# Turning the unrolled token-tile loops of an expert layer into loops on the chip, with one index buffer in place of two

## The chip, the cores and the metric

The kernel runs on one core of one Trainium2 chip. The metric is the device time of one execution in microseconds (us). Three executions of the kernel before took 5270.96, 5271.92 and 5281.02 us; the median is 5271.92 us.

## The reference

The reference is a backbone of two layers over 512 latent tokens and 256 context tokens, with a width of 1024, in float32. A layer has two halves. The first is a modulated norm, one input projection, four parallel head groups (latent attention, windowed attention, neighbourhood attention, retention) and an output projection. The second half, which the change is about, is a feed-forward part of 16384 experts with product keys:

```python
PEER_HEADS = 8
PEER_NKEYS = 128
PEER_EXPERTS = PEER_NKEYS * PEER_NKEYS
PEER_TOPK = 16
PEER_DKEY = 256
```

For each token and each of 8 heads, two sets of 128 key scores are cut to their 16 best, the 256 sums of these are cut to the 16 best again, and each winner names one expert. So a token has 8 x 16 = 128 experts. Expert e has two rows of 1024 numbers, u and v. The result of a token is the sum over its 128 experts of gate x gelu(x . u) x v, where the gates are a softmax over the 16 scores of a head.

## The kernel before

**Tiles and slots.** Tokens are worked on in tiles of 128, one token per partition. The first layer has 6 tiles (2 of context, 4 of latents), the second only the 4 latent ones. A tile has 128 slots (`SLOTS`): slot s is expert number s of each of its 128 tokens. For each slot POOL issues one gather (an indirect DMA) of 128 rows of 8 KB, u and v side by side, from the table `uv` into a ring of 11 places (`UVRING`) in SBUF.

**What happens to a slot.** DVE multiplies the u half with the token row and sums it (the "dot", line 1415, semaphore `dot`). ACT applies the gelu for two slots at a time (line 1069, `gel`). DVE writes a 128x128 diagonal matrix of gate x gelu (line 1407, `dg`). TensorE multiplies the diagonal with the v half into an accumulator in PSUM (line 782) and counts the slot up on `em`. POOL may gather into a ring place again once `em` says that the slot which used it is done (line 1516). Slots 0 to 6 of the next tile take the places of slots 121 to 127, and slots 7 to 10 those of slots 117 to 120.

**Choosing the next tile's experts.** While DVE works on tile i it also chooses the experts of tile i + 1, in 24 small pieces put between its dots: from slot 12 on, one piece after every fourth slot, three pieces for a head (`choose_keys` twice, `choose_pairs` once). A head thus spans 12 slots. Its last instruction (line 1352) writes 16 indices straight into one of two buffers, `istages[(i + 1) % 2]`, and counts `istg` up by one; POOL waits for `istg` once per head (line 1512). The two buffers take turns, since the gathers of tile i still read theirs.

**The end of a tile.** After the last dots, DVE writes the last two diagonals, waits until TensorE has finished slot 127, multiplies the accumulator with a table (line 1439), adds it to the stream `xs` (line 1442), copies the gates and the next token row (lines 1398 and 1399) and goes on.

**Order.** Everything here is written out by Python `for` loops: each engine's instructions for all tiles stand one behind the other, and each wait compares a semaphore with a constant. A helper, `Chain` (`link`), counts DVE's own steps on a semaphore, where an instruction needs the result of the one before it; `then_max` also counts up a second semaphore.

Of the kernel before, what the change touches and what calls it, by code (L numbers as in the profile page):

```python
# [108 lines left out]
class Chain:  # L109


    def __init__(self, eng, sem):
        self.eng, self.sem, self.n = eng, sem, 0

    def __call__(self, ins):
        self.n += 1
        ins.then_inc(self.sem, 1)
        self.eng.wait_ge(self.sem, self.n)

    def then_max(self, ins):  # L120

        self(ins)
        self.eng.sem_inc(self.own, 1)


# [20 lines left out]
def first_layer_counts():  # L146

    c = {}
    for value, names in (
        (TILES, "c0 c0r c1 c1r c4 c4e c5 c5d c5e ckn ckr cks kd qe qt rke rkt sqe sqt u vme vmm "  # L150
                "ge gx gr gv oc inner osq pfb rg rm ro ry rye ryt stg xa xf"),
        (2 + PH * (TILES - 1), "istg"),
        (2 * TILES, "op og xo"),
        (4, "c2 c2e c3 c3e"),
        (HEADS, "kn kne qd qdt"),
        (1, "cd cke ckq ckt dabs dex dln kr krc kre krr krt krz kte lg kd8 st"),
        (2 * HEADS, "dt dtm"),
        (2 * PH, "fq fqe fs fse"),
        (ADA_CHUNKS, "mps mrow"),
        (4 * HEADS, "nb"),  # L160
        (16 * 2, "nt rtab gt gt2"),
        (16 * 8, "small"),
        (TILES - CT, "rope rop2"),
        (CT + 7, "vne vnt"),
        (16 * ADA_CHUNKS // 2, "ms0 ms1 ab0 ab1"),
        (16 * PH, "sd0 sd1"),
        (16 * (TILES - 1), "sl"),
        (TILES * SLOTS, "dg em"),
        (TILES * SLOTS // BATCH, "dot gel"),
    ):  # L170
# [27 lines left out]
def build(nc, a, out):  # L198
    ctx = ExitStack()
    with ctx:  # L200
# [107 lines left out]
        gx = small[:, 5 * SLOTS:7 * SLOTS].rearrange("p (a b) -> p a b", b=SLOTS)  # L308
        istage_2 = small[:, 7 * SLOTS:8 * SLOTS].bitcast(U32)
        istages = (istage, istage_2)  # L310

# [19 lines left out]
        def _(sp):  # L331
# [36 lines left out]
            for L in range(LAYERS):  # L368
# [20 lines left out]
                for q in range(2):  # L389
                    sp.wait_ge(S(f"sd{q}"), B(f"sd{q}", L) + 16 * PH)  # L390
                for i in range(TILES - lo - 1):
                    sp.wait_ge(S("istg"), B("istg", L) + 2 + PH * i)
                    sp.dma_start(scn, scores_d[i + lo + 1]).then_inc(S("sl"), 16)
            for t in range(TILES - CT):
# [6 lines left out]
        def _(pe):  # L401
# [36 lines left out]
            for L in range(LAYERS):  # L438
# [337 lines left out]
                pe.wait_ge(S("fse"), B("fse", L) + 2 * PH)  # L776
                for i in range(len(tiles)):
                    pe.wait_ge(S("stg"), B("stg", L) + i + 1)
                    for s in range(SLOTS):
                        pe.wait_ge(S("dg"), B("dg", L) + SLOTS * i + s + 1)  # L780
                        for h in range(2):
                            m = pe.matmul(ps[:, h, :], dg[:, s % 8, :], uvr[:, s % UVRING, D + 512 * h:D + 512 * h + 512],  # L782
                                          start=(s == 0), stop=(s == SLOTS - 1))
                        m.then_inc(S("em"), 1)
# [3 lines left out]
        def _(act):  # L788
# [13 lines left out]
            for L in range(LAYERS):  # L802
# [270 lines left out]

                for i in range(len(tiles) - 1):
                    expert_gelus(i, True)
# [11 lines left out]
        def _(v):  # L1087
# [15 lines left out]
            for L in range(LAYERS):  # L1103
# [227 lines left out]

                def choose_pairs(top, out, h):

# [17 lines left out]
                    link(v.tensor_scalar(sel[:, 0, :], sel[:, 0, :], float(NKEYS), float(L * EXPERTS), ALU.mult, ALU.add))  # L1351
                    return v.tensor_tensor(out, sel[:, 0, :], sel[:, 1, :], ALU.add)

# [14 lines left out]
                for j in range(2 * PH):  # L1368
# [10 lines left out]
                    if j % 2:  # L1379
                        v.wait_ge(S("fse"), B("fse", L) + j + 1)  # L1380
                        choose_keys(lambda w: stage[:, w, lo * P:(lo + 1) * P], (0, 1))
                        last = choose_pairs(top_1, idxn_1[:, j // 2, :], j // 2)
                        link(last)

                link(v.tensor_copy(top, top_1))
                indices_out(idxn_1, early)
                v.wait_ge(S("istg"), B("istg", L) + 2)
                gates_ahead(0)
                if L < LAST:
# [4 lines left out]
                def tile_body(i, s, ahead, last_one=False):  # L1394
# [3 lines left out]
                    v.tensor_copy(gstage[:, :], gx[:, 0, :])  # L1398
                    v.tensor_copy(xt, h2[:, t, :]).then_inc(S("stg"), 1)
                    v.wait_ge(S("stg"), B("stg", L) + i + 1)  # L1400
# [8 lines left out]
                    for q in range(NQ):  # L1409
# [13 lines left out]
                        if ahead and (q - CHOOSE_FROM) % CHOOSE_EVERY == 0 and 0 <= h < PH and part == 2:  # L1423
                            last = choose_pairs(top, istages[(i + 1) % 2][:, h * TOPK:(h + 1) * TOPK], h)
                            last.then_inc(S("istg"), 1)
                            v.wait_ge(S("istg"), B("istg", L) + 2 + PH * i + h + 1)
                        if last_one and L < LAST and q == NQ // 2:
# [5 lines left out]
                        if ahead and q == GATES_AT + 1:  # L1433
                            gates_ahead(i + 1)
                    diagonals(NQ - 1)
                    v.wait_ge(S("em"), B("em", L) + SLOTS * i + SLOTS)
# [3 lines left out]
                    v.wait_ge(S("xa"), B("xa", L) + i + 1)  # L1440
                    xrow = xs[:, t, :]
                    v.tensor_tensor(xrow, xrow, gjunk, ALU.add).then_inc(S("xf"), 1)
                    v.wait_ge(S("xf"), B("xf", L) + i + 1)

                for i, t in enumerate(tiles[:-1]):
                    tile_body(i, 0 if t < CT else 1, True)
                tile_body(len(tiles) - 1, 1, False, last_one=True)
# [5 lines left out]
        def _(g):  # L1453
            for L in range(LAYERS):
# [50 lines left out]

                def gathers(i):
                    for s in range(SLOTS):
                        if i == 0 and s in (0, (PH - 1) * TOPK):
                            g.wait_ge(S("istg"), B("istg", L) + (1 if s == 0 else 2))
                            g.sem_inc(S("asked"), 1)  # L1510
                        if i and s % TOPK == 0:
                            g.wait_ge(S("istg"), B("istg", L) + 2 + PH * (i - 1) + s // TOPK + 1)
                            g.sem_inc(S("asked"), 1)
                        if s >= UVRING or i:
# [3 lines left out]
                        g.indirect_dma_start(uvr[:, s % UVRING, :], None, a["uv"],  # L1518
                                             bass.IndirectOffsetOnAxis(ap=istages[i % 2][:, s:s + 1], axis=0)).then_inc(S(f"uv{s % UVRING}"), 16)

                for i in range(TILES - lo):
                    gathers(i)

# [48 lines left out]
```

## Time and profile before

| what | value |
|---|---|
| median of three executions | 5271.92 us |
| the profiled execution | 5270.96 us, span 5269.2 us |
| mean granted TensorE clock | 0.884 of full speed |
| TensorE matmul busy | 4275.7 us (81%) |
| DVE busy | 3146.8 us (60%) |
| POOL busy | 1498.5 us (28%) |
| gathers of expert rows | 1280, on queue q0: 1347.13 MB of 1489.70 MB in all |
| instruction queues | q8 89 packets, 1.46 MB; q14 115 packets, 0.94 MB |
| expert stage of layer 1 | from about 1150 to 3155 us |
| expert stage of layer 2 | from about 3930 to 5255 us |

The span is the time from the first to the last instruction, so about 1.8 us lie around it. The share of an engine is an average over the span; the two expert stages together are some 63% of it. A row of the timeline gives start, duration, engine, line and operation, and in square brackets how long the engine stood idle before it and what ended that.

### The profile page before, as it was taken

How to read it: one execution, taken by the hardware profiler on the slowest of the kernel's cores; microseconds unless marked ns; L12 is line 12 of the kernel's file. 1: busy time of each engine (PE TensorE's matmuls, PEld its weight loads, DVE VectorE, ACT ScalarE, POOL GpSimd, SP SyncE). 2: the span in 40 equal slices, each digit the busy share in tenths (PEclk: the TensorE clock that was granted, in tenths of full speed). 3: DMA queues.
4: the chain of work that ended last, by engine and by line, in shares of the span. 5: the costliest groups of instructions: out<-in, count | busy, mean ns of one | idle time of the engine just before them, and what ended most of it. 6: DMA issues, size and time to landing. Idle time of an engine off the chain costs nothing.

```text
span 5269.2 us, 37538 instructions
## 1 busy us (share of the span) xinstructions
PE 4275.7 (81%) x11220; PEld 2065.7 (39%) x11220; DVE 3146.8 (60%) x8145; ACT 492.9 (9%) x1467; POOL 1498.5 (28%) x1376
## 2 busy tenths in 40 slices
PE   8999999987777777777777778999887777777777
PEld 1477635552323333232332225765442323233322
DVE  1052322348878788787886652523367878788665
ACT  1131110100000000000000001211100000000100
POOL 0000000004434444343444330000004444344443
PEclk9877698998898988988889997787798898988999
DMA  7100032349999999999999991011139999999998
GB/s 253 50 9 17 20 112 84 98 158 381 415 405 420 404 419 414 407 420 402 419 415 407 421 380 39 9 32 37 60 118 422 415 406 418 401 422 415 407 422 354
DMA packets 277772, 1489.70 MB, mean 283 GB/s; under 512 B 24152, under 2 KB 69848, under 8 KB 112704
## 3 DMA queue, kind: packets, MB, share of 16 engines
q0 software_dynamic: 185888, 1347.13, 62.1%
q1 hardware_dynamic: 66512, 114.85, 6.6%
q10 hardware_dynamic: 25168, 25.32, 1.4%
q8 instruction: 89, 1.46, 0.1%
q14 instruction: 115, 0.94, 0.0%
HBM read 1474.52 MB, written 12.68 MB: 282 GB/s over the span
## 4 chain that ended last, share of the span: by engine, by line
PE 44%; DMA 30%; DVE 13%; issue 10%; POOL 2%; ACT 1%; DVEq 0%; ACTq 0%; POOLq 0%; SPq 0%
DMA X<-in_uv_dram,hT 29%; PE ps L782 11%; PE ps L427 8%; PE ps L750 4%; PE ps L566 4%; PE ps L448 3%; PE ps L603 3%; POOL X L1518 2%; PE ps L578 2%; DVE hT L1407 1%; DVE X L1415 1%; PE ps L631 1%; DVE X L1349 1%; DVE X L1347 1%; DVE X L1350 1%
## 5 line engine op out<-in xcount | busy, mean ns | idle before, releaser
L782 PE MATMUL ps<-X,hT 128*128 128x512 f32 x5120 | 2468.0, 636 | 834.1 <-DVE hT L1407 833.1
L1518 POOL DMA_INDIRECT X<-in_uv_dram,hT x1280 | 1423.0, 1112 | 2387.6 <-PE ps L782 1628.4
L782 PEld LDWEIGHTS ps<-X,hT 128*128 128x128 f32 x5120 | 1007.1, 203 | 2294.5 <-issue 1239.9
L1415 DVE CUSTOM_DVE_ANT_0 X<-hT,X 128x1024 f32<-128x1024 f32 x1280 | 1541.6, 1224 | 608.8 <-DMA X<-in_uv_dram,hT 577.3
L1069 ACT ACTIVATE hT<-hT 128x2 f32<-128x2 f32 x640 | 130.1, 203 | 3068.2 <-DVE hT L1415 3068.1
L1407 DVE TENSOR_SCALAR hT<-ident,hT 128x128 f32<-128x128 f32 x1280 | 383.5, 344 | 1.5 <-ACT hT L1069 1.5
L427 PE MATMUL ps<-wring,hT 128*128 128x512 f32 (+2 forms) x736 | 308.4, 581 | 2.5 <-ACT yT L939 1.4
L750 PE MATMUL ps<-hT,wring 128*128 128x512 f32 x512 | 227.6, 598 | 2.2 <-ACT hT L860 2.2
L1488 POOL TENSOR_TENSOR X<-X 128x256 f32<-128x256 f32 x32 | 23.1, 724 | 702.4 <-DVE att L1202 692.6
L448 PE MATMUL ps<-wring,cT 128*2 128x512 f32 x384 | 181.7, 629 | 39.7 <-DMA wring<-in_ada_w_dram 19.1
L566 PE MATMUL ps<-X 64*128 64x256 f32 (+3 forms) x464 | 208.9, 597 | 3.7 <-ACT yT L939 1.4
L427 PEld LDWEIGHTS ps<-wring,hT 128*128 128x128 f32 x736 | 140.1, 195 | 166.1 <-issue 161.2
L603 PEld LDWEIGHTS ps<-X 128*128 128x128 f32 x1024 | 189.2, 277 | 0.1
L603 PE MATMUL ps<-X 128*128 128x64 f32 x1024 | 188.4, 352 | 0.0
L1198 DVE TENSOR_REDUCE att<-ps 128x1 f32<-128x512 f32 (+3 forms) x120 | 87.2, 727 | 145.1 <-PE ps L566 142.6
L427 PE MATMUL ps<-wring,yT 128*128 128x512 f32 x320 | 145.4, 616 | 8.3 <-DVE X L1289 3.5
L750 PEld LDWEIGHTS ps<-hT,wring 128*128 128x128 f32 x512 | 95.9, 192 | 112.2 <-issue 109.3
L566 PEld LDWEIGHTS ps<-X 64*128 64x128 f32 (+1 forms) x464 | 116.3, 279 | 48.8 <-issue 22.4
L1378 DVE COPY X<-ps 128x768 f32<-128x768 f32 (+1 forms) x32 | 26.4, 824 | 167.3 <-PE ps L762 167.1
L578 PE MATMUL ps<-ident,X 128*128 128x128 f32 x512 | 116.1, 371 | 7.3 <-ACT X L951 7.2
L1415 DVE DVE_READ_ACCUMULATOR2_ANT hT<- 128x1 f32 x1280 | 106.0, 83 | 0.0
L448 PEld LDWEIGHTS ps<-wring,cT 128*2 128x2 f32 x384 | 32.2, 88 | 182.6 <-issue 177.2
(239 smaller groups left out, 2754.9 us busy)
## 6 DMA issues: line engine op xcount, KB each, us to landing
wring<-in_ada_w_dram SPq DMA_DIRECT2D x48, 1024.0 KB, 5.1
wring<-in_w_in_dram SPq DMA_DIRECT2D x24, 1024.0 KB, 5.2
X<-in_uv_dram,hT POOLq DMA_INDIRECT x1280
wring<-in_peer_wq_dram SPq DMA_DIRECT2D x16, 1024.0 KB, 5.6
wring<-in_w_out_dram SPq DMA_DIRECT2D x8, 1024.0 KB, 5.0
X<-scores SPq DMA_DIRECT2D x8, 1024.0 KB, 9.6
X<-mods ACTq DMA_DIRECT2D x12, 512.0 KB, 9.0
scores<-X ACTq DMA_DIRECT2D x16, 384.0 KB
```

The source lines that it names most:

```text
L427: m = pe.matmul(ps[:, t, c0:CH], hT_or_y[0][:, k, t * P:(t + 1) * P], wring[:, g % WRING, kk, c0:CH], start=(k == 0), stop=(k == KD - 1))
L448: m = pe.matmul(ps[0:2, 6 + c % 2, :], cT[:, k, :], wsl(g, k, 0, CH), start=(k == 0), stop=False)
L566: m = pe.matmul(ps[:, 2 * (i % 2) + at // 512, at % 512:at % 512 + c], q, k[:, first + done:first + done + c], start=True, stop=True)
L578: m = pe.transpose(ps[:, 4 + b // 4, (b % 4) * P:(b % 4 + 1) * P], pr[:, i % 2, b * P:(b + 1) * P], ident[:, :])
L603: m = pe.matmul(ps[:, 6 + i % 2, 0:HD], pT[:, i % 2, b * P:(b + 1) * P], v, start=(b == 0), stop=(b == len(rows) - 1))
L750: m = pe.matmul(ps[:, 2 * (j % 2), :], by_columns(g)[:, k, c0:c0 + P], hT[:, k, NCTX:TOK], start=(k == 0), stop=(k == KD - 1))
L782: m = pe.matmul(ps[:, h, :], dg[:, s % 8, :], uvr[:, s % UVRING, D + 512 * h:D + 512 * h + 512], start=(s == 0), stop=(s == SLOTS - 1))
L1069: nc.scalar.activation(agel[:, q * BATCH:(q + 1) * BATCH], adot[:, q * BATCH:(q + 1) * BATCH], ACT.Gelu).then_inc(S("gel"), 1)
L1198: link(v.reduce_max(att[:, 0, c:c + 1], flat[:, 0:w], AX))
L1407: v.tensor_scalar(dg[:, s_ % 8, :], ident[:, :], agel[:, s_:s_ + 1], gstage[:, s_:s_ + 1], ALU.mult, ALU.mult).then_inc(S("dg"), 1)
L1415: m = v.tensor_tensor_reduce(uvr[:, s_ % UVRING, 0:D], xt, uvr[:, s_ % UVRING, 0:D], 1.0, 0.0, ALU.mult, ALU.add, adot[:, s_:s_ + 1])
L1518: g.indirect_dma_start(uvr[:, s % UVRING, :], None, a["uv"], bass.IndirectOffsetOnAxis(ap=istages[i % 2][:, s:s + 1], axis=0)).then_inc(S( ...
```

## The change

Four things change together.

- On SyncE, TensorE, ScalarE, DVE and POOL the loop over tiles becomes a loop on the chip (`Fori`): the body stands once in the program, and a branch leads back. Waits in a body compare a semaphore with a register that is computed from the loop's counter. The first tile's gathers on POOL and the last tile on ScalarE and DVE stay outside the loops; DVE has two loops in the first layer (tiles 0 and 1, and 2 to 4).
- Since a body can't name a buffer that changes with the turn, the two index buffers become one (`istage`). `choose_pairs` writes its 16 indices as float into `idxn`, and one cast of all 128 (`indices_out(idxn)`) fills `istage` behind the last dots and the diagonals of slots 124 and 125, ahead of those of 126 and 127.
- POOL waits for `istg` once per tile, ahead of the tile's first gather, in place of once per head.
- The load of the next key scores on SyncE waits for a new semaphore `topk`, which DVE counts up when the last head is chosen.

```diff
     def __call__(self, ins):
         self.n += 1
         ins.then_inc(self.sem, 1)
-        self.eng.wait_ge(self.sem, self.n)
+        self.eng.wait_ge(self.sem, self.turns + self.n)
...
+    def loop(self, first, end, per):
+        before = self.n
+        with self.eng.Fori(first, end) as i:
+            self.turns = (i - first) * per
+            yield i
+        assert self.n == before + per, self.n - before
+        self.turns, self.n = 0, before + per * (end - first)
...
-        istage_2 = small[:, 7 * SLOTS:8 * SLOTS].bitcast(U32)
-        istages = (istage, istage_2)
+        idxn = small[:, 7 * SLOTS:8 * SLOTS].rearrange("p (h k) -> p h k", k=TOPK)
...
-                for i in range(TILES - lo - 1):
-                    sp.wait_ge(S("istg"), B("istg", L) + 2 + PH * i)
-                    sp.dma_start(scn, scores_d[i + lo + 1]).then_inc(S("sl"), 16)
+                with sp.Fori(0, TILES - lo - 1) as i:
+                    sp.wait_ge(S("topk"), B("topk", L) + i + 1)
+                    sp.dma_start(scn, scores_d[bass.ds(i + lo + 1, 1)].rearrange("t p j n -> p (t j) n")).then_inc(S("sl"), 16)
...
-                for i in range(len(tiles)):
+                with pe.Fori(0, len(tiles)) as i:
...
-                for i in range(len(tiles) - 1):
+                with act.Fori(0, len(tiles) - 1) as i:
                     expert_gelus(i, True)
...
-                    return v.tensor_tensor(out, sel[:, 0, :], sel[:, 1, :], ALU.add)
+                    return v.tensor_tensor(idxn[:, h, :], sel[:, 0, :], sel[:, 1, :], ALU.add)
...
-                            last = choose_pairs(top, istages[(i + 1) % 2][:, h * TOPK:(h + 1) * TOPK], h)
-                            last.then_inc(S("istg"), 1)
-                            v.wait_ge(S("istg"), B("istg", L) + 2 + PH * i + h + 1)
+                            last = choose_pairs(top, idxn, h)
+                            if h < PH - 1:
+                                link.then_max(last)
+                            else:
+                                last.then_inc(S("topk"), 1)
+                                v.wait_ge(S("topk"), B("topk", L) + i + 2)
...
+                    if ahead:
+                        indices_out(idxn)
                     diagonals(NQ - 1)
...
-                for i, t in enumerate(tiles[:-1]):
-                    tile_body(i, 0 if t < CT else 1, True)
+                if lo == 0:
+                    for i in link.loop(0, CT, CHOOSE_STEPS * PH + 2):
+                        tile_body(i, 0, True)
+                for i in link.loop(CT - lo, len(tiles) - 1, CHOOSE_STEPS * PH + 2):
+                    tile_body(i, 1, True)
...
-                def gathers(i):
+                def gathers(i, first):
+                    g.wait_ge(S("istg"), B("istg", L) + (1 if first else i + 2))
+                    g.sem_inc(S("asked"), 1)
...
-                        if i and s % TOPK == 0:
-                            g.wait_ge(S("istg"), B("istg", L) + 2 + PH * (i - 1) + s // TOPK + 1)
-                            g.sem_inc(S("asked"), 1)
...
-                for i in range(TILES - lo):
-                    gathers(i)
+                gathers(0, True)
+                with g.Fori(1, TILES - lo) as i:
+                    gathers(i, False)
```

**DVE at the end of a tile, before.** From the diagonals of the slots 124 and 125 on (`ps` is the accumulator, `hT` holds diagonals, gates, indices and token row, `X` the ring):

```order
L1407 TENSOR_SCALAR hT<-ident,hT 128x128 [waits em,gel]
L1407 TENSOR_SCALAR hT<-ident,hT 128x128 [waits em]
L1407 TENSOR_SCALAR hT<-ident,hT 128x128 [waits em,gel]
L1407 TENSOR_SCALAR hT<-ident,hT 128x128 [waits em]
L1439 TENSOR_TENSOR hT<-ps,hT 128x1024 [waits gt2,em]
L1442 TENSOR_TENSOR xs<-xs,hT 128x1024 [waits xa]
L1398 COPY hT<-hT 128x128 [waits xf]
L1399 COPY hT<-yT 128x1024
```

**The same place in the change,** from the second diagonal of slots 124 and 125 to the branch:

```order
L1416 TENSOR_SCALAR hT<-ident,hT 128x128 [waits em]
L1373 CAST hT<-hT 128x128
L1412 REGISTER_ALU
L1415 REGISTER_ALU [waits gel]
L1416 TENSOR_SCALAR hT<-ident,hT 128x128 [waits em]
L1415 REGISTER_ALU
L1416 TENSOR_SCALAR hT<-ident,hT 128x128 [waits em]
L1450 REGISTER_ALU
L1453 TENSOR_TENSOR hT<-ps,hT 128x1024 [waits gt2,em]
L1456 REGISTER_ALU [waits xa]
L1456 TENSOR_TENSOR xs<-xs,hT 128x1024
L128 REGISTER_ALU [waits xf]
```

The cast of the 128 indices (L1373) is new between the two pairs of diagonals, each wait has an instruction that computes its register, and a compare-and-branch follows behind the last row.

**POOL at the start of a tile's gathers, before** (every row is a gather into the ring `X`):

```order
L1518 DMA X<-in_uv_dram,hT 128x2048 [waits em] x15
L1518 DMA X<-in_uv_dram,hT 128x2048 [waits istg,em]
L1518 DMA X<-in_uv_dram,hT 128x2048 [waits em] x15
L1518 DMA X<-in_uv_dram,hT 128x2048 [waits istg,em]
L1518 DMA X<-in_uv_dram,hT 128x2048 [waits em] x15
```

**The same place in the change:**

```order
L1538 UNCONDITIONAL_BRANCH
L1538 ISA
L1532 ISA [waits istg]
L1534 DMA X<-in_uv_dram,hT 128x2048 [waits em]
L1532 REGISTER_ALU
L1534 DMA X<-in_uv_dram,hT 128x2048 [waits em]
```

The wait for the indices stands once at the head of the body; in both kernels no gather can pass the one ahead of it. On DVE, in a head's last piece, the end of `choose_pairs` before:

```order
L1349 TENSOR_TENSOR X<-X 128x256 [waits dve]
L1350 TENSOR_REDUCE X<-X 128x16 [waits dve]
L1351 TENSOR_SCALAR X<-X 128x16 [waits dve]
L1352 TENSOR_TENSOR hT<-X 128x16 [waits dve]
L1415 ISA X,hT<-hT,X 128x1024 [waits uv2,istg]
```

and in the change:

```order
L1357 TENSOR_TENSOR X<-X 128x256 [waits dve]
L118 REGISTER_ALU
L1358 TENSOR_REDUCE X<-X 128x16 [waits dve]
L118 REGISTER_ALU
L1359 TENSOR_SCALAR X<-X 128x16 [waits dve]
L118 REGISTER_ALU
L1360 TENSOR_TENSOR hT<-X 128x16 [waits dve]
L118 REGISTER_ALU
L1423 REGISTER_ALU [waits dve]
L1424 ISA X,hT<-hT,X 128x1024 [waits uv0]
```

The work is the same, with one register instruction more for each wait. DVE has 616 rows of this kind for a tile before, and 1018 in the loop's body, of which 393 are register instructions; TensorE has one more for each slot, POOL one for each gather, ScalarE one for each gelu.

## Rows read from the trace of the kernel before

**Rows 1.** The page: granted clock, DMA share and GB/s in 40 slices of the span.

```profile
PEclk9877698998898988988889997787798898988999
DMA  7100032349999999999999991011139999999998
GB/s 253 50 9 17 20 112 84 98 158 381 415 405 420 404 419 414 407 420 402 419 415 407 421 380 39 9 32 37 60 118 422 415 406 418 401 422 415 407 422 354
```

**Rows 2.** Waits of DVE in 1540:1780 (waiter <- awaited: us in total, times, longest).

```profile
DVE X L1415 <- DMA X<-in_uv_dram,hT: 17.9, 16, 2.2
DVE X L1415 <- DVE X L1329: 2.8, 15, 0.2
```

**Rows 3.** Timeline of DVE, four dots late in the second tile.

```profile
1818.12 1.23 DVE L1415 CUSTOM_DVE_ANT_0 X<-hT,X 128x1024 f32<-128x1024 f32 x1 [1.25 <-DMA X<-in_uv_dram,hT]
1820.62 1.22 DVE L1415 CUSTOM_DVE_ANT_0 X<-hT,X 128x1024 f32<-128x1024 f32 x1 [0.75 <-DMA X<-in_uv_dram,hT]
1823.11 1.23 DVE L1415 CUSTOM_DVE_ANT_0 X<-hT,X 128x1024 f32<-128x1024 f32 x1 [1.26 <-DMA X<-in_uv_dram,hT]
1825.59 1.23 DVE L1415 CUSTOM_DVE_ANT_0 X<-hT,X 128x1024 f32<-128x1024 f32 x1 [0.73 <-DMA X<-in_uv_dram,hT]
```

**Rows 4.** Timeline of POOL from gather 127 of tile 0 on.

```profile
1489.55 0.95 POOL L1518 DMA_INDIRECT X<-in_uv_dram,hT  x1 [2.30 <-PE ps L782]
1502.17 0.96 POOL L1518 DMA_INDIRECT X<-in_uv_dram,hT  x1 [11.68 <-PE ps L782]
1505.43 0.95 POOL L1518 DMA_INDIRECT X<-in_uv_dram,hT  x1 [2.30 <-PE ps L782]
1507.15 0.95 POOL L1518 DMA_INDIRECT X<-in_uv_dram,hT  x1 [0.77 <-PE ps L782]
```

**Rows 5.** Windows at the same place: engines' busy us, PEclk, DMA share, GB/s.

```profile
1496.00:1500.00 4.00, 2.74 (x7) 1.14 (x7) 2.98 (x6) 0.20 (x1) 0.00 (x0) 1.00 1.01 420
1501.00:1504.00 3.00, 1.73 (x4) 0.68 (x4) 2.20 (x5) 0.20 (x1) 0.96 (x1) 1.00 0.31 82
1504.00:1507.00 3.00, 2.34 (x6) 0.76 (x4) 1.75 (x3) 0.00 (x0) 0.95 (x1) 1.00 0.84 325
1507.00:1510.00 3.00, 2.42 (x6) 1.22 (x7) 1.30 (x6) 0.20 (x1) 0.95 (x1) 1.00 0.99 336
1510.00:1513.00 3.00, 3.00 (x8) 1.33 (x8) 0.00 (x0) 0.00 (x0) 1.85 (x2) 1.00 0.99 333
1513.00:1516.00 3.00, 1.72 (x4) 0.41 (x3) 1.23 (x1) 0.00 (x0) 1.46 (x3) 1.00 0.95 325
```

**Rows 6.** The chain that ended last, in 1486:1520 (start us, us, what).

```profile
1489.55 16.46 DMA X<-in_uv_dram,hT
...
1507.58 7.15 PE ps L782 x16
...
1518.14 1.23 DVE X L1415
```

**Rows 7.** Timeline of DVE: diagonals 124 to 127, then dot 7 of the next tile.

```profile
1507.18 1.11 DVE L1407 TENSOR_SCALAR hT<-ident,hT 128x128 f32<-128x128 f32 x4
...
1528.45 1.22 DVE L1415 CUSTOM_DVE_ANT_0 X<-hT,X 128x1024 f32<-128x1024 f32 x1 [1.18 <-DMA X<-in_uv_dram,hT]
```

**Rows 8.** Timeline: a cast of indices on DVE, and the gather that waits for it.

```profile
1152.78 0.22 DVE L1365 CAST hT<-X 128x112 uint32<-128x112 f32 x1 [0.32 <-PE ps L769]
1153.89 1.04 POOL L1518 DMA_INDIRECT X<-in_uv_dram,hT  x1 [320.95 <-DVE hT L1365]
```

**Rows 9.** Timeline of POOL: first gather of the tiles 4 and 5.

```profile
2494.20 0.97 POOL L1518 DMA_INDIRECT X<-in_uv_dram,hT  x1 [11.30 <-PE ps L782]
2818.89 0.96 POOL L1518 DMA_INDIRECT X<-in_uv_dram,hT  x1 [10.71 <-PE ps L782]
```

**Rows 10.** DMA queues in 2500:2823 (packets, MB, share of 16 engines).

```profile
q0 software_dynamic: 18356, 133.73, 100.5%
q8 instruction: 4, 0.07, 0.1%
q14 instruction: 9, 0.07, 0.1%
```

**Rows 11.** Timeline of DVE: dots 103 and 104 of tile 4.

```profile
2764.41 1.23 DVE L1415 CUSTOM_DVE_ANT_0 X<-hT,X 128x1024 f32<-128x1024 f32 x1
2767.90 1.23 DVE L1415 CUSTOM_DVE_ANT_0 X<-hT,X 128x1024 f32<-128x1024 f32 x1 [2.26 <-DMA X<-in_uv_dram,hT]
```

**Rows 12.** Timeline of DVE inside `choose_pairs`.

```profile
1625.03 0.42 DVE L1335 TENSOR_TENSOR X<-X 128x256 f32<-128x256 f32 x1
1625.59 0.43 DVE L1338 MAX8 hT<-X 128x8 f32<-128x256 f32 x1
...
1628.83 0.42 DVE L1347 TENSOR_TENSOR X<-X,iota 128x256 f32<-128x256 f32 x1
1629.29 0.42 DVE L1349 TENSOR_TENSOR X<-X 128x256 f32<-128x256 f32 x1
```

More of the change, by code:

```diff
@@ L112, in __init__ @@
     def __init__(self, eng, sem):
-        self.eng, self.sem, self.n = eng, sem, 0
+        self.eng, self.sem, self.n, self.turns = eng, sem, 0, 0
     def __call__(self, ins):
@@ L150, in first_layer_counts @@
         (TILES, "c0 c0r c1 c1r c4 c4e c5 c5d c5e ckn ckr cks kd qe qt rke rkt sqe sqt u vme vmm "
-                "ge gx gr gv oc inner osq pfb rg rm ro ry rye ryt stg xa xf"),
-        (2 + PH * (TILES - 1), "istg"),
+                "ge gx gr gv oc inner osq pfb rg rm ro ry rye ryt topk stg xa xf"),
+        (TILES + 1, "istg"),
         (2 * TILES, "op og xo"),
@@ L1330, in choose_keys, with choose_pairs @@
                     link.then_max(m)
-                def choose_pairs(top, out, h):
+                def choose_pairs(top, idxn, h):
                     v.tensor_copy(i12f, i12)
@@ L1381, in _ @@
                         choose_keys(lambda w: stage[:, w, lo * P:(lo + 1) * P], (0, 1))
-                        last = choose_pairs(top_1, idxn_1[:, j // 2, :], j // 2)
+                        last = choose_pairs(top_1, idxn_1, j // 2)
                         link(last)
@@ L1387, in _ @@
                 v.wait_ge(S("istg"), B("istg", L) + 2)
+                v.sem_inc(S("topk"), 1)
                 gates_ahead(0)
@@ L1398, in tile_body @@
                     v.tensor_copy(gstage[:, :], gx[:, 0, :])
-                    v.tensor_copy(xt, h2[:, t, :]).then_inc(S("stg"), 1)
+                    v.tensor_copy(xt, h2[:, bass.ds(t, 1), :].rearrange("p a b -> p (a b)")).then_inc(S("stg"), 1)
                     v.wait_ge(S("stg"), B("stg", L) + i + 1)
@@ L1440, in tile_body @@
                     v.wait_ge(S("xa"), B("xa", L) + i + 1)
-                    xrow = xs[:, t, :]
+                    xrow = xs[:, bass.ds(t, 1), :].rearrange("p a b -> p (a b)")
                     v.tensor_tensor(xrow, xrow, gjunk, ALU.add).then_inc(S("xf"), 1)
                     v.wait_ge(S("xf"), B("xf", L) + i + 1)
-                for i, t in enumerate(tiles[:-1]):
-                    tile_body(i, 0 if t < CT else 1, True)
+                if lo == 0:
[3 more added lines that the diff above has]
+                    tile_body(i, 1, True)
                 tile_body(len(tiles) - 1, 1, False, last_one=True)
@@ L1504, in _ @@
                     g.tensor_tensor(o[:, 0:GW], o[:, 0:GW], o[:, GW:2 * GW], ALU.add).then_inc(S("ry"), 1)
-                def gathers(i):
+                def gathers(i, first):
+                    g.wait_ge(S("istg"), B("istg", L) + (1 if first else i + 2))
+                    g.sem_inc(S("asked"), 1)
                     for s in range(SLOTS):
-                        if i == 0 and s in (0, (PH - 1) * TOPK):
-                            g.wait_ge(S("istg"), B("istg", L) + (1 if s == 0 else 2))
+                        if first and s == (PH - 1) * TOPK:
+                            g.wait_ge(S("istg"), B("istg", L) + 2)
                             g.sem_inc(S("asked"), 1)
-                        if i and s % TOPK == 0:
-                            g.wait_ge(S("istg"), B("istg", L) + 2 + PH * (i - 1) + s // TOPK + 1)
-                            g.sem_inc(S("asked"), 1)
-                        if s >= UVRING or i:
+                        if s >= UVRING or not first:
                             used = s - UVRING if s >= UVRING else s + UVRING * (slot_uses(s) - 1) - SLOTS
@@ L1518, in gathers @@
                         g.indirect_dma_start(uvr[:, s % UVRING, :], None, a["uv"],
-                                             bass.IndirectOffsetOnAxis(ap=istages[i % 2][:, s:s + 1], axis=0)).then_inc(S(f"uv{s % UVRING}"), 16)
-                for i in range(TILES - lo):
-                    gathers(i)
+                                             bass.IndirectOffsetOnAxis(ap=istage[:, s:s + 1], axis=0)).then_inc(S(f"uv{s % UVRING}"), 16)
+                gathers(0, True)
+                with g.Fori(1, TILES - lo) as i:
+                    gathers(i, False)
 _KERNEL_OUT = "out_0_dram"
```

## The prediction, as put on record before the changed kernel ran

> **What bounds the kernel now.** I read the slices of the page first. In the expert stages of the two layers the 16 DMA engines are full, slice after slice at 400 to 420 GB/s [rows 1]. So the transfer of the expert rows is the suspect there, and elsewhere the change moves nothing: outside the two stages I put it at 0.
>
> Next come DVE's waits in the middle of a tile. In 240 us DVE stands still 17.9 us for gathers, 16 times [rows 2]. It keeps up, with about 2.2 us to spare per head (240 us hold eight heads of 12 slots). Late in a tile, with no choosing left, each dot waits for its gather, and the dots start 2.49 us apart (1818.12 to 1825.59 is 7.47 us for three) [rows 3]. That is the DMA engines' pace, 1.05 MB in 2.49 us or 421 GB/s, what the stretch ahead of a tile's end shows too (420) [rows 5]. A tile is 128 x 2.49 = 318.7 us of pure transfer; its first gathers start 2818.89 - 2494.20 = 324.7 us apart [rows 9]. The stage is bound by DMA, with 6.0 us lost in this tile.
>
> Then the seam between two tiles. Gather 127 is issued at 1489.55 and POOL then stands still for 11.68 us, since gather 0 of the next tile needs the place of slot 121 [rows 4]. So DMA already runs dry today: 82 GB/s in 1501:1504, and 325 to 336 in the 12 us behind it [rows 5].
>
> **The change part by part.**
>
> *Indices only at the end of the tile.* Today gather 0 is issued at 1502.17, about four slots ahead of the last dot. In the change it waits for a cast behind the last dots. Gather 127 lands at 1489.55 + 16.46 = 1506.01 [rows 6]; the diagonals behind the last dots start at 1507.18, four in 1.11 us, and the cast stands behind the first two of them, at about 1507.8 [rows 7]. A cast of 112 indices takes 0.22 us, and the gather that waits for it starts 0.89 us after its end [rows 8]; I add 0.1 us for the second wait (istg, then em) and its register. Gather 0 is issued at 1507.8 + 0.2 + 0.9 + 0.1 = 1509.0, that is 6.8 us later.
>
> Not all of this is lost. Today the gathers behind gather 0 are held by TensorE, which frees places at its own pace (2.30 and 0.77 us of idle time on POOL [rows 4]); the rates of 1504:1516 against 421 mean 12 x (1 - 330/421) = 2.6 us of holes. In the change TensorE has freed slots 121 to 123 by then and works the last four off in 7.15 us [rows 6], 1.8 us each, which is faster than the 2.49 us of a gather, so these holes close. Check by dot 7 of the next tile, which today waits for its gather until 1528.45 [rows 7]: 26.28 us after the first issue, of which 7 x 2.49 = 17.4 is transfer and 2.6 holes, so an issue needs 6.25 us to its landing on an empty queue. In the change dot 7 gets its data at 1509.0 + 6.25 + 17.4 = 1532.7. The seam costs 4.2 us more.
>
> DVE's own tail at the seam (wait for TensorE, two tensor operations, two copies) ends with the first dot at 1518.14 [rows 6], by when gather 0 has landed (1515.3) and gather 1 lands soon. It grows by the cast of 0.2 us, some register instructions and the branch. Gather 11 needs slot 0's place back. It lands no earlier than 1532.7 + 4 x 2.49 = 1542.7, so its issue may come as late as 1536.4, and slot 0 is done some 10 us after the first dot. So some 7 us more of tail are hidden; if that cover goes, each us beyond it counts once per seam.
>
> There are 8 seams (5 in layer 1, 3 in layer 2). 8 x 4.2 = 34 us. Bounds: if none of today's holes close, 8 x 6.8 = 54; if the first issue is only 5.5 later and all holes close, 8 x 2.9 = 23.
>
> *More instructions on DVE.* DVE's body has 1018 rows against 616 today, a factor of 1.65. Semaphore instructions stand in neither count, and the change has fewer of them, since a register instruction carries the wait; with them I put the factor at about 1.4, an estimate. Instructions are fetched by the same DMA engines: q14 shows 9 packets in a tile [rows 10]. Such a packet is nothing in bytes, but dot 104 of tile 4 starts 3.49 us after dot 103 and not 2.49, with 2.26 us of waiting for its gather [rows 11]: a gather lands when its slowest engine is done, and one engine was late by 1 us. Of the 6.0 us lost in tile 4, 2.6 are the holes at the seam, as worked out above, so 3.4 are three or four such fetches. With 1.4 to 1.65 times the instructions they grow by 1.4 to 2.2. I take +2.0 us a tile, for the eight tiles that loop: +16 us. Bounds: 0, if the delay is not DVE's fetches, and 1 us for each of three more packets a tile, +24.
>
> The Trainium skill, Advanced Engine Details and Errata, section ISA Cache, gives each engine 32 KB for instructions, 128 KB on TensorE, in lines of 16 KB. With instructions of 64 bytes (Perfetto Trace Analysis, Per-instruction lifecycle) DVE's body is at least 65 KB and would be fetched anew in each turn, whereas TensorE's would stay. The trace has smaller packets on q14, 0.94 MB in 115. If instead DVE's body stayed too, the second rival below is what follows.
>
> *Register instructions.* In a head DVE gets 42 of them: 23 for its own chain, 6 for `gel`, 12 for `em`, 1 for the ring. No row shows one. From below: 0, if they run while the engine is busy with the instruction ahead; the cheap operations of a head still take 0.17 to 0.43 us each. From above: a step behind `then_max`, where a semaphore instruction stands between, starts 0.14 us after the one ahead ends (1625.45 to 1625.59), and one behind a plain `link` 0.04 us (1629.25 to 1629.29) [rows 12]; so 0.10 us for an instruction of the sequencer that blocks, 4.2 us a head. Against that stand 2.2 us to spare. I take 0 on the path, as the case nearest to most of them: the waits ahead of dots and diagonals are met long before, and dots take 1.2 us each. On POOL and ACT there is room anyway (POOL issues a gather each 1.7 us at worst, TensorE has 7 us for four slots).
>
> *The rest.* The load of the next scores is released at the same point as before. The float indices cost one `then_max` step per head (0.1 us, hidden like the others). Fewer fetches for TensorE (4 packets of q8 a tile [rows 10]) give back nothing that I can see in the landings: 0, at most 1 us a tile.
>
> Sum, against the profiled execution of 5270.96 us, 1 us below the median: 34 + 16 = 50, so 5321 us, 1.0% slower.
>
> **Rivals.** *A: DVE becomes the bound in the choosing stretch.* If each register instruction costs 0.1 us there, a head takes 4.2 - 2.2 = 2.0 us longer. 8 heads x 8 tiles x 2.0 = 128 us, plus the seams' 34: about 5433 (the fetches then hide). It decides from 0.052 us each; at 0.07 it is 0.7 us a head, 45 us, 5350. For it: the margin is only 7%. Against it: DVE's steps are long against a sequencer's.
>
> *B: loops take the fetches out, and the kernel gets faster.* If bodies stay in instruction memory, the 3.4 us a tile go, and the 2 us that TensorE's and ScalarE's fetches may hide behind them with it: 8 x 5.4 = 43 us gained against the 23 that the seams cost at least, 5251. It decides where the fetches save more than the seam costs. For it: fetches visibly delay gathers [rows 11]. Against it: the DVE body grows to 1018 rows.
>
> *C: no change.* The seam costs only its lower bound of 2.9 us, and the fetches of bodies that stay give back as much: 8 x (2.9 - 2.9) = 0, 5271.
>
> *D: the branch back stalls.* If DVE's first instructions behind the branch come 12 us late rather than under 7, each seam costs 5 us more: 40, 5365.
>
> **How the numbers follow.** The forecast has 0.62, with a range of its own of 5294 (seam 23, fetches 0) to 5350. A has 0.17, D 0.08, B 0.05, C 0.08. Below 5290 lie B and C, and above 5410 the strong form of A, 0.1 or a little more; the range of 5290 to 5410 leaves about that out. A measurement of this kernel tells changes of more than 0.2%, 10.5 us. Faster by more: 0.05 (B). Within: 0.08 (C). Slower by more: 0.87.
>
> **What would show it.** The seam: gather 0 of a tile issued about 3 us behind the landing of gather 127, POOL idle some 18 to 19 us ahead of it in place of 10 to 12, and released by DVE's cast, not by TensorE; a hole in the GB/s of some 9 us, then 420 at once. The fetches: fewer packets on q8, 11 to 13 on q14 in a tile, and tiles of about 331 us from first issue to first issue. A would show as waits of DVE for gathers going to nothing in the choosing stretch, with GB/s below 410 there, and gaps inside `choose_pairs` of more than 0.04 us; D as a long gap ahead of the copy at the start of a tile. The forecast is wrong if tiles get shorter than today's 324.7 us, or if POOL's first gather is not what starts late.

## The result: 1.7% slower, and the profile after

The change takes 5363.73 us (median of four executions, 5359.59 to 5372.27) against 5273.09 us (four, 5270.96 to 5281.02). Three further executions of it took 5357.05, 5357.49 and 5368.82. The ratio is 1.0168, with a 95% interval of 1.0153 to 1.0183. It is slower by 90.6 us; the forecast was 50 slower, at 5321.

The page of the changed kernel first: the slices, and the two queues that carry instructions (packets, MB, share of 16 engines). The kernel before has 37538 instructions on its page.

```profile
span 5364.2 us, 43150 instructions
...
GB/s 256 41 9 24 12 110 90 100 169 416 408 388 408 382 421 406 382 411 376 414 406 383 422 376 38 9 32 36 69 132 417 407 390 407 383 412 405 391 422 349
...
q8 instruction: 58, 0.95, 0.1%
q14 instruction: 165, 1.35, 0.1%
```

The stages are still full of transfer, but every second or third slice now falls to 376 to 391 GB/s, where [rows 1] has 400 and more nearly throughout. Queue q8, which I take for TensorE's, carries 31 packets fewer than before. Queue q14, whose packets grow with the instructions of DVE and of POOL (experiments 3 and 6), carries 50 more.

The seam between tiles 0 and 1, as [rows 4] shows it before. The timeline of POOL, from gather 127 on:

```profile
1496.19 0.95 POOL L1534 DMA_INDIRECT X<-in_uv_dram,hT  x1 [2.30 <-PE ps L790]
1514.56 0.95 POOL L1534 DMA_INDIRECT X<-in_uv_dram,hT  x1 [17.42 <-DVE hT L1373]
```

The timeline of DVE at the same place: the last dot, two diagonals, the cast, two diagonals, the two tensor operations, and the first copy of the next turn.

```profile
1511.69 1.23 DVE L1424 CUSTOM_DVE_ANT_0 X<-hT,X 128x1024 f32<-128x1024 f32 x1 [1.23 <-DMA X<-in_uv_dram,hT]
1512.84 0.08 DVE L1424 DVE_READ_ACCUMULATOR2_ANT hT<- 128x1 f32 x1
1512.84 0.60 DVE L1416 TENSOR_SCALAR hT<-ident,hT 128x128 f32<-128x128 f32 x2
1513.36 0.22 DVE L1373 CAST hT<-hT 128x128 uint32<-128x128 f32 x1
1513.49 0.59 DVE L1416 TENSOR_SCALAR hT<-ident,hT 128x128 f32<-128x128 f32 x2
1520.41 1.22 DVE L1453 TENSOR_TENSOR hT<-ps,hT 128x1024 f32<-128x1024 f32 x1 [6.33 <-PE ps L790]
1521.76 1.22 DVE L1456 TENSOR_TENSOR xs<-xs,hT 128x1024 f32 x1
1528.71 0.23 DVE L1407 COPY hT<-hT 128x128 f32<-128x128 f32 x1 [5.72 <-issue]
```

And the windows there (busy us of each engine, granted clock, DMA share, GB/s), which answer to [rows 5]:

```profile
1503.00:1507.00 4.00, 3.65 (x8) 1.44 (x8) 2.02 (x7) 0.20 (x1) 0.00 (x0) 1.00 0.81 336
1507.00:1509.00 2.00, 0.73 (x3) 0.45 (x3) 1.51 (x4) 0.20 (x1) 0.00 (x0) 1.00 0.06 25
1509.50:1511.50 2.00, 2.00 (x6) 0.76 (x4) 0.96 (x2) 0.00 (x0) 0.00 (x0) 1.00 0.05 20
1511.20:1516.00 4.80, 3.57 (x9) 1.32 (x8) 2.40 (x7) 1.49 (x2) 1.14 (x2) 1.00 0.00 0
1518.00:1521.00 3.00, 2.38 (x6) 0.76 (x4) 0.59 (x1) 0.00 (x0) 2.09 (x4) 1.00 0.98 404
```

Three things are to be seen. Gather 0 is now released by the cast, 1514.56 - 1511.69 = 2.9 us behind the landing of gather 127, and no longer 3.8 us ahead of it: 6.7 us later. DMA has a hole from 1507 to about 1516, in two parts. In its first part, the last stretch ahead of the landing, 1507 to 1511.2, the share is 0.06 and 0.05, which is 1 engine of 16 (0.0625): **one engine finishes gather 127 some 4 us behind all others**, and the dot waits for it. In its second part, 1511.2 to 1516, no engine moves anything. The first part was there before in a smaller form, the share of 0.31 in 1501:1504 of [rows 5]; the second was not. The emptiest whole microsecond of that seam, in the kernel before, still has one or two engines at work:

```profile
1502.00:1503.00 1.00, 0.36 (x1) 0.30 (x2) 0.84 (x4) 0.20 (x1) 0.83 (x1) 1.00 0.12 49
```

The same holds at every seam: the kernel before has no moment there at which all 16 engines stand still, and the change has one of 5.0 us at each of the eight, 40 us in all.

Last, the first gather of the tiles 4 and 5, as in [rows 9], and the instruction queue between them.

```profile
2538.31 0.94 POOL L1534 DMA_INDIRECT X<-in_uv_dram,hT  x1 [20.41 <-DVE hT L1373]
...
2875.82 0.94 POOL L1534 DMA_INDIRECT X<-in_uv_dram,hT  x1 [18.44 <-DVE hT L1373]
```

```profile
q14 instruction: 17, 0.14, 0.1%
```

The tile takes 337.5 us in place of 324.7. It has 17 packets on q14 where [rows 10] has 9, and none on q8, where there were 4.

### The profile page after: what moved, and what is told of

The parts are those of the page before. It is cut to its first block, busy times and chain, and to the rows that moved or that the text cites. A ratio compares the mean times of both kernels' runs of the same rounds, so it can differ in the third digit from the quotient of the medians.

```text
span 5364.2 us, 43150 instructions
## 1 busy us (share of the span) xinstructions
PE 4287.8 (80%) x11220; PEld 2071.5 (39%) x11220; DVE 3150.7 (59%) x8153; ACT 500.3 (9%) x1473; POOL 1467.7 (27%) x1376
## 3 DMA queue, kind: packets, MB, share of 16 engines
q14 instruction: 165, 1.35, 0.1%
## 4 chain that ended last, share of the span: by engine, by line
PE 42%; DMA 31%; DVE 13%; issue 10%; POOL 2%; ACT 1%; DVEq 0%; POOLq 0%; ACTq 0%; SPq 0%
DMA X<-in_uv_dram,hT 30%; PE ps L790 10%; PE ps L435 8%; PE ps L758 4%; PE ps L574 4%; PE ps L611 3%; PE ps L456 3%; POOL X L1534 2%; PE ps L586 2%; DVE X L1424 2%; DVE hT L1416 1%; PE ps L639 1%; DVE X L1357 1%; DVE X L1355 1%; DVE X L1358 1%
## 5 line engine op out<-in xcount | busy, mean ns | idle before, releaser
L1534 POOL DMA_INDIRECT X<-in_uv_dram,hT x1280 | 1392.3, 1088 | 2502.7 <-PE ps L790 1601.7
L959 ACT ACTIVATE X<-ps,att 128x512 f32<-128x512 f32 (+3 forms) x120 | 85.1, 709 | 196.2 <-DVE att L1210 196.2
```

Of the source, the lines that this page charges most:

```text
L1534: g.indirect_dma_start(uvr[:, s % UVRING, :], None, a["uv"], bass.IndirectOffsetOnAxis(ap=istage[:, s:s + 1], axis=0)).then_inc(S(f"uv{s % ...
```

## The experiments

The theory after the first look has two terms: the seam, where the late cast lets the queue run dry, and the fetches of DVE's longer instruction stream, each of which makes one engine, and so a gather, 1 us late. The rivals are that one term is the whole, that branches or register instructions cost time on DVE itself, and that the other engines' loops cost something.

**1. Everything written out, one buffer.** The change with Python loops in place of all `Fori` (two of the places are shown; `link.loop` and ScalarE's loop become Python loops too):

```diff
-                with pe.Fori(0, len(tiles)) as i:
+                for i in range(len(tiles)):
...
-                with g.Fori(1, TILES - lo) as i:
+                for i in range(1, TILES - lo):
```

> All loops written out again by Python as in the kernel before; the single index buffer, the cast at the end of the tile and one wait of POOL per tile stay. Theory (two terms, seam and fetches): the seam alone. Gather 0 of a tile is again issued 2.9 us behind the landing of gather 127, the queue runs dry, and each of 8 seams costs 4.4 to 5 us: 35 to 40 us over the kernel before, so about 5310. Tiles have as many instruction packets on q14 as before (8 or 9). Rival (the seam is the whole change, the loops cost nothing): about 5360, the time of the change. Rival (loops are the whole): 5272.

Measured: 5317.65 us against 5275.05, ratio 1.0074 (1.0058 to 1.0091), 42.6 us slower. The timeline of POOL, first gathers of tiles 4 and 5:

```profile
2518.74 0.95 POOL L1532 DMA_INDIRECT X<-in_uv_dram,hT  x1 [17.83 <-DVE hT L1371]
...
2848.17 0.95 POOL L1532 DMA_INDIRECT X<-in_uv_dram,hT  x1 [17.37 <-DVE hT L1371]
```

POOL again waits 17 us for the cast, and the tile takes 329.4 us, 4.7 more than in [rows 9]. The windows at the first seam have the same stretch without any transfer:

```profile
1506.10:1510.80 4.70, 3.48 (x9) 1.33 (x8) 2.40 (x7) 0.20 (x1) 1.21 (x2) 1.00 0.00 0
```

At the eight seams these stretches, of 4.4 to 4.9 us each, add up to 38 us. The seam is real and about half of the loss, 5.3 us for each of the eight, and nearly all of it is time in which no engine transfers. The tile of the change is 8.1 us longer still: that is the other half, and it comes with the loops.

**2. The cast in two parts, loops kept.** Seven heads' indices are cast when the gathers that read them have landed, behind the dots of slots 112 and 113 (`EARLY_CAST` is 56), the last head's at the end:

```diff
+                        if ahead and q == EARLY_CAST:
+                            indices_out(idxn, 0, early)
...
-                        indices_out(idxn)
+                        indices_out(idxn, early)
...
-                        if first and s == (PH - 1) * TOPK:
-                            g.wait_ge(S("istg"), B("istg", L) + 2)
+                        if s == (PH - 1) * TOPK:
+                            g.wait_ge(S("istg"), B("istg", L) + (2 if first else 2 * i + 2))
```

> The change with its loops and its single buffer, but the cast in two parts: indices of heads 0 to 6 are cast behind the dots of slots 112 and 113, when the gathers that read them have landed, those of head 7 at the end of the tile; POOL waits for the second part only ahead of slot 112. So gather 0 is released by TensorE again, some 3.8 us ahead of the landing of gather 127. Theory (two terms): the seam's term goes, the fetches stay: 35 to 45 us less than the change, 5320 to 5328; q14 stays at 15 to 17 packets a tile. Rival (the stall of DVE behind the branch back, 5.6 us in some seams, is what costs): no gain, 5360, as DVE's tail stays.

Measured: 5330.85 us, ratio 1.0105 (1.0088 to 1.0122). The change had 1.0168, so 0.63% of the time, some 33 us, come back, a little under what was expected; 56 us stay. The page has the same 165 packets on q14 as the change. So a single buffer need not cost the whole seam.

The 56 us that stay hold more than fetches, however. At three seams (behind tiles 2, 3 and 4) gather 0 still comes late, 13.4 to 14.3 us of POOL's idle time in place of 10.7, and all engines stand still for 0.7 us. And where DVE's loop branches back, DVE now starts the next tile late, TensorE frees slot 0 late, and POOL waits for it so long that the 11 gathers in flight run out. The timelines of DVE and POOL behind the seam of tiles 2 and 3, and a window there:

```profile
2193.59 0.23 DVE L1408 COPY hT<-hT 128x128 f32<-128x128 f32 x1 [5.60 <-issue]
2198.51 1.22 DVE L1425 CUSTOM_DVE_ANT_0 X<-hT,X 128x1024 f32<-128x1024 f32 x1 [4.08 <-issue]
2207.94 1.65 POOL L1537 DMA_INDIRECT X<-in_uv_dram,hT  x1 [15.37 <-PE ps L791]
```

```profile
2209.00:2210.00 1.00, 1.00 (x4) 0.41 (x3) 1.00 (x3) 0.03 (x1) 0.69 (x2) 1.00 0.00 0
```

Gather 11 is issued 33.4 us behind gather 0 here, and a second hole opens, at the end of which all engines stand still for 1.5 us. The seam of tiles 3 and 4 shows the same, with 1.9 us, and the three other branches back a smaller hole. So the stall of the branch, hidden in the change by its late gather 0, comes out when gather 0 is early. What it costs here was not measured by itself, and the 56 us are no price for the fetches alone.

**3. The kernel before with more sequencer work on DVE** (`PADS` is 7), no branch and no register:

```diff
+                        if q % 8 != 7:
+                            for _ in range(PADS):
+                                v.sem_inc(S("pad"), 1)
                         for s_ in range(q * BATCH, (q + 1) * BATCH):
```

> The kernel before, written out and with two buffers, plus 392 increments of an unused semaphore per tile on DVE (7 ahead of each of 56 of the 64 pairs of diagonals), instructions that only DVE's sequencer works on; as many as the change adds register instructions. No branch, no register. Theory (fetches): three more packets on q14 a tile, each making one gather land 1 us later: 10 tiles x 3 = 30 us, about 5302, with 11 or 12 packets a tile. Rival (loops cost by branches and registers, not by length): 5272. Rival (sequencer work slows DVE): DVE's waits for gathers fall to nothing and the time rises by over 60 us.

Measured: 5307.63 us, ratio 1.0062 (1.0045 to 1.0079), 32.6 us slower. The page:

```profile
span 5305.6 us, 40938 instructions
...
q14 instruction: 142, 1.16, 0.1%
```

27 packets more than the 115 before, and 1.2 us for each. The page has 3400 instructions more and not 3920: the first increment of a group carries a wait that needed a semaphore instruction of its own before. That is 126 instructions for a packet. The length of DVE's stream costs by itself.

**4. DVE written out, all other engines looped** (`link.loop` with a Python `for`).

> The change with DVE alone written out again; TensorE, ScalarE, SyncE and POOL keep their loops, the single buffer and the late cast stay. Theory (fetches of DVE's longer stream): the same as with everything written out, within 5 us, so about 5310, since the other engines' loops neither cost nor give. Rival (the other engines' loops cost, POOL's register instruction ahead of each gather above all): nearer to 5360.

Measured: 5317.20 us, ratio 1.0074 (1.0058 to 1.0091), the same as the first experiment's. The page:

```profile
span 5318.0 us, 40427 instructions
...
q8 instruction: 58, 0.95, 0.1%
q14 instruction: 133, 1.09, 0.1%
```

The loops of TensorE, ScalarE, POOL and SyncE cost nothing and give nothing, though they take 31 packets off q8 and put 18 more on q14. It is DVE's loop that costs: 5363.73 - 5317.20 = 46.5 us. (The two were timed against different executions of the kernel before; by the ratios it is 50 us, and their intervals allow some 38 to 61.)

**5. Fewer instructions on DVE.** The kernel before without a counter that nobody waits for:

```diff
     def then_max(self, ins):
         self(ins)
-        self.eng.sem_inc(self.own, 1)
```

> The kernel before without the increments of max_steps, a semaphore that nobody waits for: 12 sequencer instructions per head less on DVE, 96 a tile. Theory (fetches of DVE's stream): three quarters of a packet less a tile, 10 tiles, 1.0 to 1.2 us each: 7 to 9 us faster, 5266. Rival (padding only cost because it held up DVE's sequencer): no change, 5274.

Measured: 5268.52 us against 5274.69, ratio 0.9988 (0.9979 to 0.9997), 6.2 us faster, with 6 packets fewer:

```profile
q14 instruction: 109, 0.89, 0.0%
```

**6. More instructions on POOL,** three increments behind each gather.

> The kernel before with 384 increments of an unused semaphore per tile on POOL, 3 behind each gather, in place of DVE's 392 of the third experiment. As many more packets on q14. Theory as refined by the traces (DVE's fetches all delay the same one of the 16 engines, so they add up, and that engine ends a tile 4 to 5 us behind the others; POOL's fetches fall to another engine, which has time): within 5 us of before, 5274 to 5279. Rival (each packet on q14 costs 1 us, whoever fetches): 30 us, 5305.

Measured: 5273.29 us against 5274.69, ratio 1.0000 (0.9991 to 1.0010). The page:

```profile
q14 instruction: 145, 1.19, 0.1%
```

30 packets more, as many as in the third experiment, and no time. So it is not the packet as such that costs. DVE's fetches add up, and POOL's don't. With the one engine that ends a tile late, the plain reading is that DVE's fetches all fall to that one engine and POOL's to another, which has time to spare. The trace doesn't name the engine of a packet, so this assignment is inferred.

**7. The ring runs on across tiles.** All written out, two buffers. Only the place of a slot changes, to `n_ % UVRING` with `n_ = SLOTS * i + s`, and with it the waits for that place; of the edit, the line that issues a gather:

```diff
-                        g.indirect_dma_start(uvr[:, s % UVRING, :], None, a["uv"],
+                        g.indirect_dma_start(uvr[:, n_ % UVRING, :], None, a["uv"],
```

> The kernel before, with the ring running on across tiles: slot s of tile i takes place (128 i + s) mod 11 in place of s mod 11, so gather 0 of a tile needs the place of slot 117 of the tile before, not of slot 121. Everything written out, two buffers. Theory (seams): gather 0 is issued some 10 us earlier, the queue no longer runs dry, and the 2 us that a seam loses today go: 8 x 2 = 16 us faster, 5258. Rival (the one late engine never runs dry today, so nothing is lost at the seam): no change, 5274.

Measured: 5276.01 us against 5274.69, ratio 1.0002 (0.9993 to 1.0011). The expectation missed, and the rival holds. The windows of its trace where [rows 5] has the hole:

```profile
1501.00:1504.00 3.00, 3.00 (x8) 1.28 (x8) 1.28 (x3) 0.00 (x0) 0.70 (x2) 1.00 1.02 426
1504.00:1507.00 3.00, 1.74 (x5) 0.68 (x4) 2.26 (x6) 0.20 (x1) 1.53 (x2) 1.00 1.02 426
```

The hole is gone, 426 GB/s where there were 82 and 325, and the time has not moved. The reading that fits is this: the engines that idled there before had only been waiting for the late one, which never stood still, and what they do earlier now, they wait for later. In the kernel before, that hole is then a symptom of one late engine and not a loss of its own.

**8. Both edits,** the ring that runs on and no unused counter.

> The two edits before together: the ring runs on across tiles, and the increments of max_steps are left out. Theory: the gains add, 16 + 8 = 24 us faster than before, 5250.

Measured: 5264.92 us, ratio 0.9979 (0.9970 to 0.9988), 9.8 us faster. The counter's part holds (6 to 10 us); the ring's 16 us were expected in vain.

**9. The padding of experiment 3 doubled,** 14 increments in place of 7.

> The third experiment with 14 increments in place of 7: 784 sequencer instructions a tile more on DVE than before. Theory (fetches of DVE's stream, each costs the same): twice the third experiment's loss, about 52 packets on q14 more than before and 60 to 66 us, so about 5338. Rival (with so much work DVE's sequencer becomes the bound): well over 5370, with DVE hardly waiting for gathers.

Measured: 5341.13 us against 5272.72, ratio 1.0127 (1.0111 to 1.0142), 68.4 us slower. The page:

```profile
span 5334.7 us, 44858 instructions
...
q14 instruction: 172, 1.41, 0.1%
```

And DVE's waits for gathers in 1540:1780 (us in total, times, longest):

```profile
DVE X L1419 <- DMA X<-in_uv_dram,hT: 21.5, 21, 2.2
```

57 packets more than before, again 1.2 us each, and twice the loss of the third experiment. The page has 7320 instructions more, 128 for a packet. With 784 increments a tile, 732 instructions more than before, DVE still waits for gathers, so it has not become the bound.

**10. One wait less per pair of diagonals,** added to the eighth:

```diff
-                            if s_ >= 8:
+                            if s_ >= 8 and (s_ % BATCH or q == NQ - 1):
                                 v.wait_ge(S("em"), B("em", L) + SLOTS * i + s_ - 7)
```

> The ring that runs on and no max_steps increments, and besides the wait for em ahead of the first diagonal of a pair is left out where the landing of the second dot's gather already says that the slot eight before it is done. That wait shared an instruction with the wait for gel and so needed a semaphore instruction of its own: 58 fewer a tile on DVE. Theory (fetches): half a packet less a tile, 5 us faster than the eighth experiment, 5260. Rival: no change against it, 5265.

Measured: 5258.99 us against 5272.72, ratio 0.9969 (0.9958 to 0.9981). The page:

```profile
q14 instruction: 104, 0.85, 0.0%
```

It is the fastest version of the study, 0.31% faster than the kernel before and 2.0% faster than the change, with no engine's real work touched. Against the eighth the ratio fell by 0.10%, 5 us, as expected, but the two intervals (0.9970 to 0.9988 and 0.9958 to 0.9981) overlap for most of their width, so this last step is not shown.

## Why the prediction was right, and where it was not

The direction holds, and 5363.73 lies in the range of 5290 to 5410, but above the forecast's own range of 5294 to 5350: the forecast has 50 us, the runs 90.6. The wide range reached so far up for rivals A and D, and neither of them is what happened. That the time lies near the 5365 of rival D is chance (and 5321 + 40 is 5361). Of the two terms, the seam was somewhat low, and the fetches had a third of their price.

- **What bounds it: right.** The DMA engines do, before and after; the other parts move by a few us only.
- **The seam's release: right.** Gather 0 was to come 6.8 us later and comes 6.7 later, released by the cast, with a hole of some 9 us. POOL stands idle 15.7 to 20.4 us at the eight seams; 18 to 19 were forecast.
- **The seam's price: somewhat low.** 34 us forecast, 42.6 in experiment 1 (30.6 to 48.0 by its interval), 5.3 for a seam and not 4.2. The forecast took the delay of 6.8 us less 2.6 us of old holes that close. Experiment 7 says that those holes had cost nothing; what a seam costs is close to the 4.4 to 4.9 us in which all engines stand still.
- **DVE's tail: right for this kernel.** The branch back does stall DVE, 5.72 us ahead of the copy; in two of the seams another 2.65 us follow soon after. The forecast gave such a stall some 7 us of cover, with gather 11 issued at most 27.4 us behind gather 0 (1536.4 - 1509.0). It is issued 24.6 to 27.4 us behind it where DVE branches back, and no hole follows. So rival D, which needed 12 us, fell. It also counted eight branches back, and there are five; at the other three seams there is no stall. The cover is the late gather 0: without it, in experiment 2, the stall opens a hole.
- **The fetches' price: the step that failed.** 2.0 us a tile and 16 us in all were forecast; 46.5 were measured (the change against experiment 4), 5.8 a tile. Two things were wrong in it.
  - The price of a packet. I took 2.6 of the 6.0 us that a tile loses as the holes of the seam, left 3.4 us for three or four fetches, and scaled these. Experiment 7 shows that the holes were no loss of time, so more of the 6.0 us must be fetches; by experiments 3 and 9 each packet that DVE adds costs 1.2 us. Why the other fetches of a tile don't show in the landings is not shown; that the other engines and the ring have room at first is a guess.
  - The number of packets. I forecast 11 to 13 in a tile; there are 17 in tile 4. The length was about right: DVE's loop adds 2723 instructions to the page (43150 - 40427), 340 a tile or 2.7 packets at 126 for each. But the pages of the change and of experiment 4 differ by 165 - 133 = 32 packets, 4 a tile. The rest comes with the branch back. Against the same tile of experiment 4, the change has 4 or 5 packets more in the five tiles that DVE enters by a branch back, and 2 or 3 in the other three: two for each branch, fetched anew. About 2 more a tile come with the other engines' loops (18 on the page) and cost nothing (experiment 4).

  32 packets at 1.2 us are 38 us, so most of the 46.5 is accounted for; the other 8 are no more than the interval allows.
- **Register instructions cost DVE nothing: right.** The waits of DVE in the same stretch of the change, to be held against [rows 2]:

```profile
DVE X L1424 <- DMA X<-in_uv_dram,hT: 23.9, 25, 1.3
```

  DVE waits 23.9 us for gathers there, more than the 17.9 before, so rival A fell. Inside `choose_pairs` steps behind `link` follow each other as before, at 0.04 us:

```profile
2635.93 0.43 DVE L1355 TENSOR_TENSOR X<-X,iota 128x256 f32<-128x256 f32 x1
2636.39 0.42 DVE L1357 TENSOR_TENSOR X<-X 128x256 f32<-128x256 f32 x1
```

- **Rivals B and C fell.** TensorE's fetches did vanish (q8 has none in tile 4 of the change, where there were 4), but experiment 4 shows that they were worth nothing here. The Trainium skill, Advanced Engine Details and Errata, section ISA Cache, gives TensorE 128 KB for instructions, four times the room of the other engines; the trace agrees with a body that stays on TensorE and one that does not on DVE. A late landing in the change, near the end of tile 4, looks like the one of [rows 11]:

```profile
2859.56 1.22 DVE L1424 CUSTOM_DVE_ANT_0 X<-hT,X 128x1024 f32<-128x1024 f32 x1 [0.74 <-DMA X<-in_uv_dram,hT]
...
2863.01 1.23 DVE L1424 CUSTOM_DVE_ANT_0 X<-hT,X 128x1024 f32<-128x1024 f32 x1 [2.22 <-DMA X<-in_uv_dram,hT]
...
2865.55 1.23 DVE L1424 CUSTOM_DVE_ANT_0 X<-hT,X 128x1024 f32<-128x1024 f32 x1 [0.79 <-DMA X<-in_uv_dram,hT]
```

  3.45 us between two dots, then 2.54: the delay of 1 us is not made up.

42.6 us (one buffer) and 46.5 (DVE's loop) are 89 of the 91 us. That they add up is no proof of its own, since experiments 1 and 4, the ends of the two differences, took the same time. Counted another way, from the trace of the change, 40 us in which all engines stand still and 32 packets at 1.2 us are 78 of the 91; the other 13 are not placed.

## What to carry to other kernels

In a stage where all DMA engines are full, an engine's instruction stream is traffic too, and it is priced by what it delays and not by its bytes: some 30 packets more cost 33 us on DVE and nothing on POOL. Dropping a counter that serves nothing gave 0.1% here, with one wait less and the ring that runs on 0.3%, and DVE's loop on the chip cost 0.9%. A hole in DMA's throughput need not be a loss: here it cost nothing while one engine was still at work in it (experiment 7), and about its length where none was (experiment 1). Look for a share of 0.06 or of 0.00 before pricing it. If a buffer must be shared between turns, let it be refilled in parts as its readers finish, so that the next turn's first transfers are still asked for ahead of the last landing; then look again at what the late start had been hiding, such as a branch's stall.

## What the runs showed of the hardware that I had not expected

- A fetch of 8 KB of instructions for DVE (1.35 MB in 165 packets, 126 to 128 instructions in each by experiments 3 and 9) delays the end by 1.2 us (experiments 3 and 9: 32.6 us for 27 packets, 68.4 for 57). At 421 GB/s 16 engines move 0.5 MB in that time, and one of them 32 KB. Why a packet of 8 KB costs so much stays open.
- The same packets for POOL cost nothing (experiment 6: 30 packets, ratio 1.0000).
- Each of DVE's five branches back in the change stalled it by 5.5 to 5.7 us and brought some two packets of instructions more. The stall was hidden there behind the late gather 0; in experiment 2 it opened holes in the transfers, in two of them with all engines still for 1.5 and 1.9 us.
- 732 instructions a tile more, all for DVE's sequencer alone, left DVE waiting for gathers (21.5 us in 240, experiment 9).
- From the last transfer of one tile to the first of the next, through the cast and the issue on POOL, the change needs 5.0 us in which nothing moves, at each of the eight seams alike.
